# Order of the TensorE products in chunks of a two-block transformer kernel: both banks of a token half together, eight high products ahead of four low ones

**Profile.** One profiled execution on the slowest core, in us unless ns is written; L12 is line 12 of the kernel. 1 busy time (PEld: TensorE's weight loads), 2 busy tenths in 40 slices (PEclk: granted clock), 3 DMA queues, 4 the chain that ended last, 5 costly groups with the idle time before them and its releaser, 6 DMA issues.

```text
span 2581.7 us, 30579 instructions
## 1 busy us (share of the span) xinstructions
PE 2545.9 (99%) x12374; PEld 2113.2 (82%) x12374; DVE 1732.7 (67%) x2308; ACT 1208.7 (47%) x1743; POOL 6.4 (0%) x16
## 2 busy tenths in 40 slices
PE   7999999999999999999999999999999999999998
PEld 4887788887877888888888888878788888888887
DVE  6887988788886866556556565546665575664665
ACT  4534445443446434435444465455564344443443
POOL 0000000000000000000000000000000000000000
PEclk9999999999999999999999999999999999999999
DMA  9994367488885785555555545534545555555553
GB/s 365 384 354 166 120 245 276 182 342 312 336 335 217 264 303 191 199 189 185 203 182 188 206 169 180 195 114 147 196 173 200 182 189 202 179 196 196 179 198 145
DMA packets 80764, 567.11 MB, mean 220 GB/s; under 512 B 9024, under 2 KB 9152, under 8 KB 16112
## 3 DMA queue, kind: packets, MB, share of 16 engines
q1 hardware_dynamic: 79488, 558.09, 58.8%
q0 software_dynamic: 1136, 7.07, 0.7%
HBM read 563.02 MB, written 2.10 MB: 219 GB/s over the span
## 4 chain that ended last, share of the span: by engine, by line
PE 84%; DVE 9%; DMA 3%; ACT 2%; issue 1%; SPq 0%; DVEq 0%; ACTq 0%
PE ps L1074 19%; PE ps L1077 19%; PE ps L1075 19%; PE ps L1118 15%; PE ps L1123 8%; DVE wl L1806 3%; DVE ACC L1827 3%; DMA raw<-stream_in 2%; ACT wh L1422 1%; DVE M L2147 1%; DMA X<-x_in 1%; PE ps L1362 1%; PE ps L1338 0%; PE ps L1197 0%; PE ps L1139 0%
## 5 line engine op out<-in xcount | busy, mean ns | idle before, releaser
L1806 DVE TENSOR_TENSOR wl<-raw,wh 128x1024 fp32r<-128x1024 f32 x845 | 996.8, 1220 | 565.5 <-ACT wh L1422 564.4
L1422 ACT ACTIVATE wh<-raw 128x1024 fp32r<-128x1024 f32 x845 | 847.2, 1049 | 716.9 <-PE ps L1077 578.9
L1077 PE MATMUL ps<-wl,U 128*128 128x512 f32 x1376 | 536.7, 390 | 1.5 <-DVE wl L1806 1.5
L1074 PE MATMUL ps<-wh,U 128*128 128x512 f32 x1376 | 538.2, 391 | 0.0
L1075 PE MATMUL ps<-wh,U 128*128 128x512 f32 x1376 | 535.6, 389 | 0.0
L1118 PE MATMUL ps<-HT,wh 128*128 128x512 f32 x1792 | 449.6, 393 | 0.0
L1074 PE MATMUL ps<-wh,HT 128*128 128x512 f32 x1096 | 437.9, 400 | 6.0 <-DVE M L2147 2.7
L1077 PE MATMUL ps<-wl,HT 128*128 128x512 f32 x1096 | 429.4, 392 | 1.5 <-DVE wl L1806 1.4
L1075 PE MATMUL ps<-wh,HT 128*128 128x512 f32 x1096 | 427.6, 390 | 0.0
L1118 PEld LDWEIGHTS ps<-HT,wh 128*128 128x128 f32 x1792 | 322.8, 189 | 58.6 <-DVE M L2184 0.2
L1077 PEld LDWEIGHTS ps<-wl,U 128*128 128x128 f32 x1376 | 258.3, 188 | 59.8 <-DVE wl L1806 5.8
(11 more groups left out here) (275 smaller groups left out, 1379.3 us busy)
## 6 DMA issues: line engine op xcount, KB each, us to landing
raw<-stream_in SPq DMA_DIRECT2D x497, 1024.0 KB, 4.8
raw<-stream_in SPq DMA_DIRECT2D x16, 896.0 KB, 7.1
raw<-stream_in SPq DMA_DIRECT2D x17, 640.0 KB, 7.3
raw<-stream_in SPq DMA_DIRECT2D x13, 512.0 KB, 4.8
M<-rows_in POOLq DMA_DIRECT2D x6, 1024.0 KB, 6.3
y_out<-X SPq DMA_DIRECT2D x3, 512.0 KB, 2.6
X<-x_in SPq DMA_DIRECT2D x1, 1024.0 KB, 5.2
X<-x_in SPq DMA_DIRECT2D x2, 512.0 KB, 13.8
```

The costliest lines, as they stand in the source:

```text
L1074: e.matmul(o, ah, H[:, c:c + bw], start=k == k0, stop=False)
L1077: ins = e.matmul(o, ah, L[:, c:c + bw], start=False, stop=end)
L1422: e.activation(H, raw[place[n][0]][:, c:c + w], ACT.Copy).then_inc(*hi.tick(p))
L1806: e.tensor_tensor(L, raw[place[n][0]][:, c:c + w], H.bitcast(F32), ALU.subtract).then_inc(*lo.tick(p))
```

**Old kernel.**

| | before |
|---|---|
| median of 3 runs, us | 2583.02 (2582.55 to 2586.34) |
| profiled execution: time / span, us | 2583.49 / 2581.7 |
| PE (matmul) busy | 2545.9 us, 99% |
| PEld (weight load) busy | 2113.2 us, 82% |
| VectorE busy | 1732.7 us, 67% |
| ScalarE busy | 1208.7 us, 47% |
| granted TensorE clock, mean share of full speed | 0.998 |

**Reference program.**

```python
# first block
h = _rmsnorm(x, g_pre_mix[l]) * (1.0 + sc1) + sh1
proj = h @ w_in[l]                       # 2048 x 11344
...
y = (jax.nn.sigmoid(ga) * ya + jax.nn.sigmoid(gb) * yb) @ w_o[l]
x = x + gt1 * _rmsnorm(y, g_post_mix[l])
h = _rmsnorm(x, g_pre_ffn[l]) * (1.0 + sc2) + sh2
f = jnp.square(jax.nn.relu(h @ w_ff1[l])) @ w_ff2[l]
x = x + gt2 * _rmsnorm(f, g_post_ffn[l])
# second block: the same shape, with w_in, w_uq, w_ukv, w_out, w_up, w_down
```

**Patch.** In a chunk of a 1024-column slab that is not the slab's last and has none of the special hooks, the two banks of a token half are done in one go: first, bank by bank, the two products with each piece's high half (eight products), then, bank by bank, the one with each piece's low half (four). At the slab's first chunk the waits for both banks come ahead of all products. Every other chunk stays as it was.

```diff
+                together = nb == 2 and not rounds and i + many < total and all(k in ((0, 1), (1, 1)) for k in hooks)
...
                     for b in range(nb):
+                        if together and b == 0:
+                            add("banks", name, ps, t, i == 0)
...
-                        add("bank", name, ps[cut:], t, b, i == 0 and not cut, i + many == total)
+                        if not together:
+                            add("bank", name, ps[cut:], t, b, i == 0 and not cut, i + many == total)
...
+        def banks_mm(name, ps, t, first):
+            k0 = SLABS[name][3]
+            for b in range(2):
+                if first:
+                    for s, k in free[2 * t + b]:
+                        e.wait_ge(*s(k))
+            for b in range(2):
+                for p in ps:
+                    H, _ = piece_memory(p)
+                    k = pieces[p]["ks"][0]
+                    a, ready = lhs(name, k, t)
+                    c, o = slice(512 * b, 512 * b + 512), bank[2 * t + b][:, :]
+                    e.wait_ge(*halves(ready))
+                    e.wait_ge(*hi(p))
+                    e.matmul(o, a[:, 0, 128 * t:128 * t + 128], H[:, c], start=k == k0, stop=False)
+                    e.matmul(o, a[:, 1, 128 * t:128 * t + 128], H[:, c], start=False, stop=False)
+            for b in range(2):
+                for p in ps:
+                    _, L = piece_memory(p)
+                    k = pieces[p]["ks"][0]
+                    a, _ = lhs(name, k, t)
+                    e.wait_ge(*lo(p))
+                    ins = e.matmul(bank[2 * t + b][:, :], a[:, 0, 128 * t:128 * t + 128], L[:, 512 * b:512 * b + 512],
+                                   start=False, stop=False)
+                    if (t, b) == (1, 1):
+                        ins.then_inc(*gemm.tick(("piece", p)))
```

More of the change, by code:

```diff
@@ L1393, in tensor @@
                 bank_mm(*what)
+            elif kind == "banks":
+                banks_mm(*what)
             elif kind == "thin":
```

**Estimate beforehand.** The prediction took TensorE to bound the kernel, its matmuls busy for 99% of the span with an unchanged 0.227 us per product. Its terms summed as 2583.0 - 8 + 6 = 2581 us, range 2572 to 2590 us.

**After the run.** Change in run time: +0.34%.

| | before | after |
|---|---|---|
| median, us | 2582.78 (8 runs) | 2592.84 (8 runs) |
| ratio to before, 95% interval | | 1.0034 [1.0023, 1.0045] |
| profiled execution: time / span, us | 2583.49 / 2581.7 | 2591.1 / 2589.3 |
| PE busy, us | 2545.9 | 2546.6 |
| PEld busy, us | 2113.2 | 2115.1 |

A forecast was written before the change was run, and what follows sets the result against it.

The forecast's parts named there:

- what the removed waits are worth: In the changed chunks, low halves are needed later; two thirds of TensorE's 12.0 us of waits go, 8 us saved.
- The added bank wait: At a slab's first chunk, waiting for two banks before any product delays ten slab starts by 0.62 us each, 6 us.
- This should cost nothing: First piece's buffer comes free 0.45 us later in chunks of 5.4 us; VectorE and ScalarE need 2.4 and 2.1 us: free.
- The prediction's own rival: Twelve later-phase slab starts wait 1.2 us for the second bank, missed low halves lie elsewhere: 2593 us; slower by over 0.2%: 0.25.

**Why the prediction was wrong.**

**The main cause.** The kernel became slower, by 10.1 us by the medians, mainly because TensorE, at a slab's first chunk, waited for both PSUM banks (the memory in which a slab's products add up) before any product. With each bank waited for ahead of its own first product, and everything else of the change kept, the kernel took 2583.1 us where the changed one took 2592.8 us, which is the time of the kernel before (2582.7 us). With the early waits alone put into the kernel before, it took 2588.6 us, 5.9 us more. The rest, 4 to 5 us (2592.8 - 2588.6, or 2592.8 - 2587.7), is the later release of the first piece's buffer, which costs only where the early waits stand: the earlier release brought the changed kernel to 2587.7 us, and with separate waits it made no difference that can be seen (1.0000 of before with it, 1.0002 without). In the profiled executions about 1.7 us of the loss came through TensorE's clock: behind one bank wait of 2.8 us, near 317 us, the granted clock stood at 0.50 of full speed for 3.4 us, so that the products ran at half their pace, in all three kernels with early waits there. Behind the wait of 2.2 us in the kernel before it did not fall; with separate waits it fell in one kernel of two.

**The step that failed: what the removed waits are worth.** The prediction took 8 us off for waits for low weight halves. Of 12.0 us of such waits 8.2 us did go (12.0 - 3.4 - 0.4), so the count was right, but as time they were mis-sized. With the order alone changed (each bank waited for by itself, the first buffer released as early as before) the kernel measured 1.0000 of before [0.9991, 1.0008]. Eight us, a ratio of 0.997, are outside that interval; a gain of up to 2 us is not. With the joint order only outside the slabs that run in phases the ratio was 1.0002 [0.9994, 1.0011], but there the early bank waits stayed and took 2.1 us between 560 and 760 us, so that run says less.

Why so little came of them stays open. Between 560 and 760 us, where 6.4 of the 12.0 us lay, ScalarE waits 94.3 us for weights to land before the change and 96.0 us with the order alone changed, and some waits for high halves (1.4 us) stand in place of those for low ones. That the landing of the weights took the gain back would be one account; no run made the weights land sooner. Against it stands that in the profiled execution with the order alone changed the waits of TensorE's weight loads in that stretch came to 4.2 us in all, where they were 8.8 us before. The same execution also lost: VectorE's instructions came 1.7 us later between 58 and 347 us, 1.6 us of it where the clock fell. So part of the removed waits may have been time, paid back at the slab starts; single executions, which differ by several us, cannot settle it.

**The added bank wait.** The prediction said that ten slab starts would wait 0.62 us longer each, 6 us. One start did move from 0.73 to 1.35 us behind the first sum, 0.62 us, and the early waits alone cost 5.9 us. The sum came out, in part by luck: with the early waits alone the first slabs lost only 0.04 to 0.08 us each, because VectorE had slack there, and the single start near 317 us lost 2.2 us, most of it by the clock, which the prediction left out.

**"This should cost nothing": the second step that failed.** The prediction held the release of a buffer 0.45 us later against 5.4 us of a chunk and called it free. By itself it was. But it stands in one loop with the bank wait: VectorE's sums let TensorE start, TensorE frees the buffer, ScalarE copies into it, VectorE subtracts and only then comes to the next sums. The two delays together are 0.62 + 0.45 = 1.07 us, and a slab in the first of the phases with sums took 14.59 us where it took 14.06 us (distance of VectorE's first sums), 0.53 us more, so by this sum the loop had some 0.54 us to spare. Either delay alone nearly fits into that: with the early release such a slab lost under 0.1 us, with separate waits nothing. Over the whole kernel the term that was put at nothing measured 4 to 5 us.

**The sum.** It set 8 us off against 6. Measured were at most 2 us against about 10. The prediction's own rival, all twelve starts of the later phases waiting for the second bank by up to 1.2 us while the low halves that are missed lie in unchanged chunks, gave 2593 us, the time that was measured. Only half of its mechanism was found: there were 13 waits for banks, 1.1 us each in the first phase with sums, but they rose by 8.0 us (6.3 to 14.3), not by 14, and the missed low halves lay in changed chunks, for their waits did go. So its number is in part luck too. Slower by over 0.2% was given a chance of 0.25, though the profile had the sign: VectorE was busy for 87% of the time from 100 to 200 us, and the starts there already waited for it.

The Trainium skill, page "Perfetto Trace Analysis", section "Identifying the Most-Contended Engine", says that the matmul's busy share is no good measure of the distance to the roofline, and to use MFU (the arithmetic of the matmuls against the peak rate) and the busy share of LDWEIGHTS. No run here tests that. For telling these two kernels apart neither share helped, with 99 and 98% for the matmuls and 82% in both for LDWEIGHTS; the idle time before the weight loads, by what ended it, did.

**What to carry to other kernels.**

When two loops are joined, look at where their waits go: a wait moved ahead of the joined loop delays all of it, and a wait beside its first use gave 9.7 us back here. Add up delays that lie in one loop of engines before holding them against the slack: two that cost a slab under 0.1 us and nothing alone cost it 0.53 us together. Look at the granted clock behind a wait that became longer. And do not book a wait that vanishes from the busiest engine as time before a run has shown it: here 8.2 us of waits went, and the order that removed them brought 2 us at most.

**What the runs showed of the hardware.**

Products that go to one bank four at a time and then two by two, with the loaded operand changed every time, kept the pace of six in a row to one bank: 0.227 us for 512 columns in either order, at a granted clock of 1.00 in those stretches. No cost of the order itself was seen in that pace.

At a granted clock of 0.50 (the 1.2 GHz level) eight such products took 3.51 us, 0.44 us each. The clock fell so behind a wait of TensorE of 2.8 to 2.9 us in four profiled executions, and did not fall behind a wait of 2.8 us in a fifth, nor behind one of 2.2 us in two others.
